# Order of merge products and row outputs in the mixer of a hybrid decoder layer

## What was changed

Three things in the mixer change. VectorE's multiply of a first piece's p2 stands ahead of the state sum, the mask and two weight products instead of behind them. TensorE makes a stage's second merge piece ahead of the z product and of `yprod(v, 2)` instead of behind them. The rows' output is cut in two: `out_dve` multiplies the product with the norm's weights without the root and writes S1 and S2, and the new `out_add` multiplies by the root (which now holds the factor 0.5) and adds the residual; `out_add` stands behind the next taps or gate in two of its three places, and straight behind `out_dve` in the third. The final sample block does both in turn.

```diff
--- before.py
+++ after.py
@@ -714,12 +714,12 @@
                     seg(u, 0)
                 if MP[i]:
                     merge_gate2(*MP[i][0])
+                for tm, dc in MP[i][1:]:
+                    merge_dc(tm, dc)
                 if u is not None:
                     zproj(u, 0)
                 if vp:
                     yprod(v, 2)
-                for tm, dc in MP[i][1:]:
-                    merge_dc(tm, dc)
 
         def turn_out(what, src, nch, ncols, b):
 
@@ -1137,7 +1137,7 @@
                     a.wait_ge(*PLd.at("rso", *((t.i, s - 1) if s else (t.i - 1, 3))))
                 a.wait_ge(*ACTd.now())
                 a.activation(out=JK[0:P, :], in_=where("o%d" % half, t.i, s)[0:P, :], func=AF.Square, scale=0.5, accum_out=SS[0:P, 8 + half:9 + half]).then_inc(
-                    *ACTd.up(("sqo", t.i, s)))
+                    *ACTd.up(("sqo", t.i, s), ("sqh", half, t.i, s)))
 
         def mixer():
             for i in range(NU + 3):
@@ -1500,18 +1500,23 @@
 
         def out_dve(t, s):
             P = t.P
-            v.wait_ge(*PLd.at("rso", t.i, s))
             v.wait_ge(*PLd.at("mt", t.i, 7))
             if s == 1 and t.i < 2:
                 v.wait_ge(*PLd.at("a3", t.i + 2))
+            v.wait_ge(*DVEd.now())
+            for half, B in enumerate((S1, S2)):
+                v.wait_ge(*ACTd.at("sqh", half, t.i, s))
+                v.tensor_tensor(out=B[0:P, :], in0=where("o%d" % half, t.i, s)[0:P, :], in1=NWM[0:P, half * 512:(half + 1) * 512], op=ALU.mult).then_inc(
+                    *DVEd.up(("xw", half, t.i, s), ("took", "o%d" % half, t.i, s)))
+
+        def out_add(t, s):
+            P = t.P
+            v.wait_ge(*PLd.at("rso", t.i, s))
             v.wait_ge(*XBd.at(t.i, s))
             for half, B in enumerate((S1, S2)):
                 c = slice(half * 512, (half + 1) * 512)
-                v.wait_ge(*DVEd.now())
-                v.scalar_tensor_tensor(out=B[0:P, :], in0=where("o%d" % half, t.i, s)[0:P, :], scalar=RS[0:P, 8:9], in1=NWM[0:P, c], op0=ALU.mult, op1=ALU.mult).then_inc(
-                    *DVEd.up(("took", "o%d" % half, t.i, s)))
-                v.wait_ge(*DVEd.now())
-                v.scalar_tensor_tensor(out=XB[0:P, c], in0=B[0:P, :], scalar=0.5, in1=XB[0:P, c], op0=ALU.mult, op1=ALU.add).then_inc(*DVEd.up(("xo", t.i, s)))
+                v.wait_ge(*DVEd.at("xw", half, t.i, s))
+                v.scalar_tensor_tensor(out=XB[0:P, c], in0=B[0:P, :], scalar=RS[0:P, 8:9], in1=XB[0:P, c], op0=ALU.mult, op1=ALU.add).then_inc(*DVEd.up(("xo", t.i, s)))
 
         def mixer():
             for i in range(NU + 3):
@@ -1532,19 +1537,21 @@
                     dt_in(t)
                 if u is not None:
                     taps(u, 0)
+                if i and MP[i - 1]:
+                    merge_dve(*MP[i - 1][0], 2)
                 if vp:
                     sadd(n, 0)
                     cbm(n)
                     wprod(n, 0)
                     wprod(n, 1)
-                if i and MP[i - 1]:
-                    merge_dve(*MP[i - 1][0], 2)
                 if i in OE:
                     out_dve(*OE[i])
                 if g == 0 and up:
                     dt_out(t)
                 if u is not None:
                     taps(u, 1)
+                if i in OE:
+                    out_add(*OE[i])
                 if vp:
                     sadd(n, 1)
                     yout(n, 0)
@@ -1557,6 +1564,8 @@
                     out_dve(*OM[i])
                 if vp:
                     ygate(n, 0)
+                if i in OM:
+                    out_add(*OM[i])
                 if g == 0 and up:
                     dt_sums(t)
                 if u is not None:
@@ -1572,6 +1581,7 @@
                     merge_dve(*MP[i][0], 1)
                 if i in OL:
                     out_dve(*OL[i])
+                    out_add(*OL[i])
                 for tm, dc in MP[i][1:]:
                     merge_dve(tm, dc, 1)
                     merge_dve(tm, dc, 2)
@@ -1693,15 +1703,16 @@
             merge_dve(ST, dc, 1)
             merge_dve(ST, dc, 2)
         out_dve(ST, 0)
+        out_add(ST, 0)
         DVEd.mark("endB")
         all_done(v, "endB")
         ffn(1)
 
 
     def pool_program(g):
-        def root_of(c, n, scale, P, key):
+        def root_of(c, n, scale, P, key, eps=EPS):
             g.wait_ge(*PLd.now())
-            g.tensor_scalar(out=RS[0:P, c:c + n], in0=SS[0:P, c:c + n], scalar1=scale, scalar2=EPS, op0=ALU.mult, op1=ALU.add).then_inc(*PLd.up())
+            g.tensor_scalar(out=RS[0:P, c:c + n], in0=SS[0:P, c:c + n], scalar1=scale, scalar2=eps, op0=ALU.mult, op1=ALU.add).then_inc(*PLd.up())
             g.wait_ge(*PLd.now())
             g.tensor_tensor(out=RS[0:P, c:c + n], in0=RS[0:P, c:c + n], in1=NHALF[0:P, 0:n], op=ALU.pow).then_inc(*PLd.up(key))
 
@@ -1959,7 +1970,7 @@
             if s or t.i:
                 g.wait_ge(*DVEd.at("xo", *((t.i, s - 1) if s else (t.i - 1, 3))))
             g.tensor_tensor(out=SS[0:P, 8:9], in0=SS[0:P, 8:9], in1=SS[0:P, 9:10], op=ALU.add).then_inc(*PLd.up())
-            root_of(8, 1, 1.0 / D, P, ("rso", t.i, s))
+            root_of(8, 1, 4.0 / D, P, ("rso", t.i, s), 4 * EPS)
 
         def rsy(v):
             g.wait_ge(*ACTd.at("sqy", v, 3))
```

## The program it belongs to

```python
x = x + 0.5 * rmsnorm(swiglu(rmsnorm(x, n_ffn1_pre), ...), n_ffn1_post)
mix = mixer(rmsnorm(x, n_mix_pre))
x = x + rmsnorm(mix, n_mix_post)
x = x + 0.5 * rmsnorm(swiglu(rmsnorm(x, n_ffn2_pre), ...), n_ffn2_post)

# in mixer(u): two branches, y_rg (a gated linear recurrence) and y_ssd (a chunked state scan)
rg_x, rg_g, z, xbc, dt_raw, g_rg, g_ssd = split(u @ w_in)
y = (y + D * xh) * silu(z)                      # SSD branch, then grouped RMSNorm
m = sigmoid(g_rg) * (y_rg @ w_proj_rg) + sigmoid(g_ssd) * (y_ssd @ w_proj_ssd)
out = m @ w_out

# rmsnorm(x, w) = x * rsqrt(mean(x * x) + 1e-6) * w
```

## Where the time went without the edit

| | |
|---|---|
| time, median of 3 runs | 2962.08 us (2959.61 to 2966.97) |
| profiled execution: time / span | 2966.2 us / 2965.2 us |
| spans of the 8 cores | 2933.1 to 2965.2 us |
| granted TensorE clock, mean by core | 0.891 to 0.901 |
| busy in the span: TensorE | 2321.5 us (78%) |
| VectorE | 1440.6 us (49%) |
| ScalarE | 1327.1 us (45%) |
| GpSimd | 907.5 us (31%) |
| chain that ended last: TensorE, DMA, VectorE, issue, ScalarE | 49%, 14%, 14%, 10%, 6% |

### Its profile

How to read it: one execution, slowest core, us unless ns; L and a number is a source line. 1 busy time by engine, 2 the same in 40 slices (tenths; PEclk the granted TensorE clock), 3 DMA queues, 4 the chain that set the end, 5 groups by cost and what they waited for, 6 DMA issues and landing times.

```text
span 2965.2 us, 48807 instructions; the slowest of 8 cores (2933.1 to 2965.2 us)
## 1 busy us (share of the span) xinstructions
PE 2321.5 (78%) x14378; PEld 1231.1 (42%) x14378; DVE 1440.6 (49%) x2334; ACT 1327.1 (45%) x2625; POOL 907.5 (31%) x1333
## 2 busy tenths in 40 slices
PE   6689796956777888788887898677356348999998
PEld 3234343423444444444444444433244223444444
DVE  1132322125998867876786777734344402322222
ACT  2132222125787866766776767655322122222211
POOL 4221111024765655544554554512000000000100
PEclk9889998978998999989998999889776568999999
DMA  9966635387974555542453422445487235201201
GB/s 176 173 96 83 104 61 106 40 146 116 147 171 97 115 135 139 139 136 86 126 148 102 157 98 87 141 167 196 145 240 222 94 121 185 72 29 58 75 22 50
DMA packets 287373, 356.18 MB, mean 120 GB/s; under 512 B 125686, under 2 KB 221950, under 8 KB 280540
## 3 DMA queue, kind: packets, MB, share of 16 engines
q1 hardware_dynamic: 130460, 288.49, 29.3%
q0 software_dynamic: 156656, 64.56, 20.5%
HBM read 366.25 MB, written 98.04 MB: 157 GB/s over the span
## 4 chain that ended last, share of the span: by engine, by line
PE 49%; DMA 14%; DVE 14%; issue 10%; ACT 6%; POOL 4%; SPq 1%; DVEq 1%; another core or an unknown queue 0%; ACTq 0%; POOLq 0%
PE bank L424 9%; PE bank L427 8%; PE bank L472 7%; PE bank L452 6%; PE bank L630 4%; DVE arena L1392 4%; DMA arena<-sss 2%; DMA arena<-mscr 2%; DMA arena<-xp 2%; PE bank L602 2%; DMA arena<-wd 2%; DMA xms<-arena 1%; PE bank L612 1%; PE bank L488 1%; PE bank L620 1%
## 5 line engine op out<-in xcount | busy, mean ns | idle before, releaser
L1392 DVE SCALAR_TENSOR_TENSOR arena<-arena 128x512 f32<-128x512 f32 (+1 forms) x600 | 501.3, 835 | 123.4 <-ACT arena L982 59.2
L472 PE MATMUL bank<-arena 128*128 128x512 bf16 (+1 forms) x1920 | 417.1, 366 | 132.2 <-DVE arena L1498 43.5
L1363 DVE TENSOR_TENSOR arena<-arena,bank 128x512 bf16<-128x512 f32 x176 | 120.7, 687 | 533.1 <-PE bank L427 503.2
L424 PE MATMUL bank<-arena 128*128 128x512 bf16 x1408 | 341.1, 386 | 30.8 <-DVE arena L1334 7.4
L452 PE MATMUL bank<-arena 128*128 128x512 bf16 (+1 forms) x1496 | 341.6, 388 | 20.4 <-DMA arena<-wd 20.4
L427 PE MATMUL bank<-arena 128*128 128x512 bf16 x1408 | 333.7, 380 | 0.0
L918 ACT ACTIVATE arena<-bank 128x512 f32<-128x512 f32 x176 | 104.7, 597 | 488.4 <-PE bank L424 488.3
L472 PEld LDWEIGHTS bank<-arena 128*128 128x128 bf16 x1920 | 165.7, 103 | 322.7 <-issue 191.5
L452 PEld LDWEIGHTS bank<-arena 128*128 128x128 bf16 (+1 forms) x1496 | 147.7, 100 | 199.5 <-issue 37.8
L1704 POOL TENSOR_SCALAR rs<-ss 128x1 f32<-128x1 f32 (+2 forms) x134 | 33.9, 253 | 614.6 <-ACT arena L860 481.3
L424 PEld LDWEIGHTS bank<-arena 128*128 128x128 bf16 x1408 | 135.7, 99 | 192.5 <-issue 43.8
(11 more groups left out here) (246 smaller groups left out, 4029.1 us busy)
## 6 DMA issues: line engine op xcount, KB each, us to landing
arena<-uscr SPq DMA_DIRECT2D x160, 512.0 KB, 6.3
arena<-mscr SPq DMA_DIRECT2D x40, 1280.0 KB, 8.0
arena<-x SPq DMA_DIRECT2D x46, 512.0 KB, 4.2
x<-arena SPq DMA_DIRECT2D x32, 512.0 KB, 6.4
o_sss<-arena SPq DMA_DIRECT2D x16, 1024.0 KB, 6.2
arena<-xp SPq DMA_DIRECT2D x30, 512.0 KB, 5.2
uscr<-win POOLq DMA_DIRECT2D x48, 256.0 KB, 7.4
arena<-w2s SPq DMA_DIRECT2D x22, 512.0 KB, 12.8
```

What stands on the lines that cost most here:

```text
L424: ins = pe.matmul(pg[:, :], F["WG"][j][:, k, o:o + 128], F["XNT"][:, k, :], start=k == 0, stop=k == 7)
L472: ins = pe.matmul(p[:, 0:t.T], slot[:, k * 256 + off:k * 256 + off + 128], X[:, k, 0:t.T], start=k == 0, stop=k == 7)
L1363: v.tensor_tensor(out=F["HT"][:, fc, :], in0=F["SG"][fc % 2], in1=BANK[2 * (fc % 2) + 1][:, :], op=ALU.mult).then_inc(*DVEd.up(("ht", ph, ...
L1392: v.scalar_tensor_tensor(out=xc[:, 0:T_], in0=wk[:, kk * sh:kk * sh + T_], scalar=PF[:, base + kk:base + kk + 1], in1=xc[:, 0:T_], op0=ALU ...
```

## Timing with the edit

The kernel now needs 1.8% less time.

| | before | after |
|---|---|---|
| median of the runs | 2964.24 us | 2909.39 us |
| ratio of the undisturbed runs | | 0.9818, 95% interval 0.9803 to 0.9833 |
| profiled execution: span | 2965.2 us | 2908.9 us |
| spans of the 8 cores | 2933.1 to 2965.2 us | 2883.8 to 2908.9 us |
| TensorE busy | 2321.5 us | 2300.6 us |

The kernel is 1.8% faster, with the same work: over the same matmuls TensorE's busy time even fell, by 21 us between the two slowest cores and by 12 us on the mean of the eight (2313.1 to 2301.1 us). Some executions show a lower granted clock on one die or both and take longer (one of the four after the change, 3115.66 us); the ratios leave them out, and for the row output alone, whose profiled execution is one of them, the stage lengths further down are of cores 0 to 3, against the same cores of before.

What follows compares the result with a forecast made beforehand. In the mixer's 32 prompt units TensorE's own queue was taken to set the pace. Credits of 20, 22 and 4 us gave 46 us at best, less some 8 us for moving waits: forecast 2924 us, range 2898 to 2952.

Steps and rivals of the forecast that it cites:

- the bank that z held: Mixer stages where two pieces share: second piece's tail waits for the silu of z, 18.5 us over 6; 22 us credited.
- The early multiply of the second merge product: Mixer, 18 stages: a projection's 41.7 us wait for VectorE to release the bank goes; 1.1 us a stage, 20 us credited.
- The next wait: Mixer: state sums come at best 0.7 us earlier, so the second state product becomes the next wait.
- The row output in two steps: Rows' outputs: multiply runs while VectorE waits for the root, about 1.6 us for each of 3 to 4 tiles; 4 credited.
- the projections' wait for the row multiply: Mixer: the 20.2 us stay, as the multiply still stands behind the weight product that waits for ScalarE.
- The 8 us for waits that move: Mixer: waits that move elsewhere on a queue this full should take some 8 us from the 46 us sum.
- The feared loss through the later z: Pair stages: z at the end holds up ScalarE's silus; with the state sum's delay, near 2980 us; slower 0.07.
- The one through the state sum: All 18 stages: merge product's 0.7 us delays sums and weight products; with the later z, near 2980 us; slower 0.07.

## Review

### Why the prediction was right, and which of its terms were off

The prediction read three waits of TensorE and VectorE from the profile, priced each, summed to 46 us, took 8 off for waits that move, and gave 2924 us (2898 to 2952). The kernel took 2909.39 us. The direction held, and the three waits acted on were the right ones; the gain was 55 us where 38 were forecast. One term was far too small, and the 8 us taken off had the right size but another cause. The figures below by stages are differences over 39 stages of the mixer, each measured on TensorE from its transposes of x to the next stage's, as a mean over cores of one profiled execution per kernel.

**The main cause is the bank that z held.** In six prompt stages TensorE makes two merge pieces. The last product of the second needed the PSUM bank of the z product, whose silu ScalarE took only in the next stage: a wait of 3.0 to 3.1 us, and behind it 16 matmuls in 5.29 us instead of 3.62. With the pieces put ahead of z alone, those six stages lost 31.6 us together, 19.2 of idle time and 12.4 of TensorE's busy time. With TensorE's order kept and only the silu moved up they lost 30.5 us. That second run shows that it is the bank and its late reader, not what stands first. In the whole change these stages lost 28.5 of the 49.3 us that the 39 mixer stages gave. The step that failed in size is this term: it was priced at 29 us (18.5 us of waits and 1.7 us of slow clock each) and then cut to 22 "as z and its silu now end the stage". There was nothing to cut: with z moved to the end no group of stages shows a loss, and with only the silu moved, where z is not at the end at all, the gain was the same.

**The early multiply of the second merge product** was credited 1.1 us in each of 18 stages, 20 us, as the second state product was expected to become the next wait. Alone it gave 18.1 us in those 18 stages and 16.8 in the mixer. The next wait was named rightly: on the slowest cores that of the second state product went from 12.6 to 44.4 us. But the balance was another than the prediction's. In the 12 of the stages that hold one tail of a piece, on the mean of the eight cores, a wait of 29.0 us went and 22.7 came back, 17.3 for the state sum and 5.4 ahead of a product of the recurrence's gates, so 6.3 would be left, 0.5 a stage and not 1.1. The rest of the 14.4 us came mostly from three other waits for ScalarE and GpSimd, which fell by 9.1 us and which the prediction did not have. The clock gave only 0.7 us there. That the sum came out near was luck: the part that comes back was priced too low, and the waits that shrink with it were left out.

**The row output in two steps** was credited 4 us, from 1.6 us for each of 3 to 4 tiles. Alone it took 5.9 us from the stages with output rows, on the mean of four cores that differ by more than that. That the projections' wait for the row multiply would stay held for the rows of the first two prompt tiles (14.7 us before and with this part alone, on the mean of four cores); for those of the third it fell from 10.4 to 5.6 us, half of which lies outside the 20.2 us that the prediction read.

**The 8 us for waits that move** had the right size and the wrong cause, and that step failed in kind. The three parts alone sum to 58.2 us in the stages (16.8 + 36.5 + 4.9) and together they gave 49.3, 8.9 less. No wait took that. TensorE's idle time fell by 41.4 us in the whole change, against 40.3 for the parts added up. Its busy time fell by 7.9 us against 17.9: the matmuls ran slower. Most of it lies in the stages with two pieces, where the busy time fell by 7.2 us with everything and by 12.4 us with the pieces ahead of z alone. There the early multiply saved 3.7 us in the kernel before, but with z out of the way the early multiply and the row output together cost 3.1 (28.5 against 31.6 us). One such stage shows how: a 1.72 us wait of the second state product, and the next 8 matmuls in 3.50 us instead of 1.89. What decides whether slow matmuls follow such a wait was not tried.

So the terms measured 16.8, 36.5 and 4.9 us, less 8.9, against a forecast of 20, 22 and 4, less 8. Another 5 us of the mean span lie outside the 39 stages. About 4.7 of them come behind them, where the last tile's output rows are; how much of that is the row output was not isolated. The feared loss through the later z did not appear in any run. The one through the state sum never outweighed the gain of the multiply alone, but it is the wait that came back, and beside the second change it goes with the cost of 3.1 us.

The Trainium skill, Perfetto Trace Analysis, section Optimizing Tensor Performance, advises that independent matmul groups rotate through PSUM banks so that ScalarE or VectorE empties one during the next group's matmuls. This kernel did rotate through four. The traces agree and add that the rotation is only as good as the place of each reader in its own queue: the 18.5 us wait vanished by moving one activation.

### What to carry to other kernels

Where banks are shared in turn, list for each wait which product held the bank and where its reader stands in the reader's queue; moving either the user or the reader gives about the same (31.6 and 30.5 us here). When a wait moves rather than goes, the next wait on the same path is only part of the balance: here 22.7 of 29.0 us came back, and 9.1 us fell in three waits for other engines. Price a removed gap of TensorE with the slow matmuls behind it (12.4 of the 31.6 us), and a gap that stays or is new with the slow matmuls that it may bring: all of the 8.9 us by which three changes together gave less than apart was busy time. And do not read a share from one stage: in the one laid out here the clock gave 1.61 of 2.76 us, in the 12 of its kind 0.7 of 14.4.

### What the runs showed of the hardware

The granted clock fell behind short gaps. After 3.04 us of idle time 16 matmuls took 5.29 us against 3.62, and in one stage with a gap of 2.52 us the mean granted clock was 0.95, against 1.00 with gaps of 0.51 and 1.72 us. Between 1.2 and 2.4 GHz that is 8 matmuls in about 3.5 us or in 1.9. In the whole change, within a block of 8 matmuls that took 3.50 us, the granted clock was 0.50 (stretch, length, busy us of PE, PEld, DVE, ACT and POOL, granted clock, DMA share, GB/s):

```profile
1054.00:1056.00 2.00, 2.00 (x6) 0.73 (x5) 1.49 (x2) 1.58 (x4) 0.99 (x2) 0.50 0.11 33
```

The length of the last gap does not settle it. In the kernel before, the 16 matmuls behind the wait of 3.0 to 3.1 us for z's bank were slow in all 48 cases (6 stages on 8 cores, 4.9 to 6.6 us); with only the early multiply the same wait stood there, and in 27 of 48 cases they took 3.61 us. In the same stages the 8 matmuls behind a wait of about 1.7 us (1.65 to 1.80) of the second state product were slow in 18 of 30 cases with only the early multiply, and in 25 of 25 with the whole change. One stage of the kernel with only the early multiply has both, a slow block behind 1.72 us (3.27 us for the 8 matmuls that follow the second state product, L544) and a fast one behind 3.09 (L630, the last product of the second piece):

```profile
1362.27 0.59 PE L544 MATMUL bank<-arena 128*128 128x256 bf16 x2 [1.72 <-DVE arena L1449]
1362.65 3.27 PE L472 MATMUL bank<-arena 128*128 128x512 bf16 x8
...
1383.78 3.61 PE L630 MATMUL bank<-arena 128*128 128x512 bf16 x16 [3.09 <-ACT arena L1012]
```

The Trainium skill, TensorE: Matmul & The Clock Gate, Part 1, tells of two states of the array clock, 1.2 and 2.4 GHz, set by how busy the engine has just been. These traces agree with the two levels: the same 8 matmuls take 1.89 us at a granted clock of 1.00 and 3.50 us where it fell to 0.50 in the block.
